# Transposes of the projected columns spread singly between the dense products of the next tile

## The chip, the cores and the metric

The kernel runs on one core of a Trainium2 chip. The metric is the device time of one execution, in microseconds; the number given for a kernel is the median over runs. The profile is one further execution, recorded by the hardware profiler.

## The reference

One step of a hybrid decoder layer over 1024 prompt tokens and 32 sample tokens (8 sequences of 4), model width 1024, all in float32. The part that matters here is the combined input projection and what is done with its columns:

```
proj = rms_norm(x) @ w_in                 # 1056 rows x 4624 columns
z, xbc, dt_raw, uv = split(proj)          # 1024, 1536, 16, 2048 columns
xbc_act = silu(conv(xbc) + conv_b)        # causal convolution over the tokens, 4 taps
y = ssd_scan(x, dt, a, b_in, c_in)        # 8 chunks of 128 tokens, 16 heads, state kept
y_ssm = group_rms_norm(y * silu(z))
u, v = split(gelu(uv)); y_sg = u * (sg_w @ rms_norm(v) + sg_b)
mix = concat(y_ssm, y_sg) @ w_out
```

A mixture of experts (32 experts, top 2 within the chosen group) and a final norm follow. They aren't touched.

## The kernel before, in words

Five engines run their own instruction streams and meet through semaphores; each stream is strictly in order. TensorE does all products, ScalarE (ACT) takes results out of PSUM through an activation, VectorE (DVE) does the elementwise work, GpSimd (POOL) forms the low parts of split weights and issues stores, and SyncE (SP) issues loads.

**The projection.** Its 4608 wide columns are cut into 36 tiles of 128 (`q`), the 1056 rows into three groups of 352 (`b`). A tile is computed transposed, columns on the partitions: `group(q, b)` (L518) adds up over eight blocks `k` of the model width, and each block is a triplet of products (L61, L62, L63: high by high, high by low and low by high parts of the operands), so a tile has 3 x 8 x 3 = 72 dense products into banks 0 to 2. `group` takes an optional function `between(k)`, called after each triplet; after the last one it signals `acc_ready` and then calls `between(7)`.

**The tiles in order.** Tiles 0 to 11 are the convolution's. For each of them ScalarE copies the three groups from PSUM to `raw` (L899, L901, L902), VectorE runs the four taps (`convolve`, L1190, lines L1203 and L1206), and ScalarE applies silu into `feat` (L940), raising `feat_ready`. Tiles 12 to 19 are z, which ScalarE takes straight from PSUM to `feat` (L908). Tiles 20 to 35 are eight pairs of a v and a u tile; each pair shares its time with one chunk of the scan.

**The turn.** Columns on the partitions must be stored with tokens on the partitions. `turn(q)` (L544) turns `feat` of tile q with nine transposes on TensorE (L561): eight of 128 tokens and one of the 32 sample tokens. Four go to bank 3, four to bank 4 and the last to a corner of bank 5, and each of these three parts raises `tr_psum`. Ahead of the set TensorE waits for `feat_ready` (tiles 0 to 9) or for ScalarE's last group of that tile (`acc_free`, z and v), and ahead of each part for the copy that freed its bank (`tr_free`). Tiles 10 and 11, and the u tiles, aren't turned. VectorE's `unload(q)` (L1178, copies L1185 and L1187) takes the three parts out of PSUM in order and raises `tr_free`; then GpSimd's `store_turned` (L1618) issues two stores to DRAM.

**Order around the change.** On TensorE: `products(q)` (three groups), then `turn(q - 1)`, then the next tile; the sets of tiles 0, 1 and 19 stand by themselves. On VectorE: `convolve(c)`, then `unload(c)`, then `convolve(c + 1)`, with the dt computation put in behind tiles 2 and 3 and constant tables behind tile 4. On ScalarE: the copies of tile q, the high part of a coming weight tile (`high_w`, L886), silu of tile q, then the copies of q + 1; behind tile 2 come exponentials for dt. On GpSimd: the low part of the weights (L1616), then the stores of the turned tile. In the scan loop, for chunk i, TensorE runs: first v group, products for the chunk, second and third v group with the segment sums between, first u group, the turn of v, second u group with one `diag` product (L668) after each triplet, third u group with two `diag` or two `old_times_c` (L677) after each triplet, and the state products. VectorE there unloads the turned v tile and then adds the diagonal products to y (L1369), waiting for eight `diag` each time. A `diag` product appears in the trace as two records.

Of the kernel before, what the change touches and what calls it, by code (L numbers as in the profile page):

```python
# [14 lines left out]
P = 128  # L15
D = 1024
KT = D // P
SEQ = 1024
DEC_B, DEC_S = 8, 4
TS = DEC_B * DEC_S  # L20
T = SEQ + TS
NT = SEQ // P
# [16 lines left out]
Q_Z, Q_V = 12, 20  # L39


def wait(eng, sem, value):

    if not (isinstance(value, int) and value <= 0):
        eng.wait_ge(sem, value)
# [8 lines left out]
def rows_of(t):  # L54
    return TS if isinstance(t, int) and t == NT else P


def split_product(nc, acc, parts_l, parts_r, start, stop):

    (lh, ll), (rh, rl) = parts_l, parts_r  # L60
    nc.tensor.matmul(acc, lh, rh, start=start, stop=False)  # L61
    nc.tensor.matmul(acc, lh, rl, start=False, stop=False)  # L62
    return nc.tensor.matmul(acc, ll, rh, start=False, stop=stop)  # L63
# [63 lines left out]
def front(nc, A, S, C, bank):  # L127


    with ExitStack() as ctx:  # L130
        def sem(name):
            return ctx.enter_context(nc.semaphore(name))
# [19 lines left out]
        feat = [at(f"feat{j}", FEAT_AT + 4224 * j, [P, T]) for j in range(2)]  # L152
# [84 lines left out]
        acc_ready, acc_free, feat_ready = sem("acc_ready"), sem("acc_free"), sem("feat_ready")  # L237
        feat_stored = [sem(f"feat_stored{j}") for j in range(2)]
        tr_psum, tr_free = sem("tr_psum"), sem("tr_free")
# [13 lines left out]
        yT_psum, yT_done, yT_stored, u_stored = sem("yT_psum"), sem("yT_done"), sem("yT_stored"), sem("u_stored")  # L253
# [31 lines left out]
        def turn_of(q):  # L285
            return q if q < 10 else q - 2 if q < Q_V else 18 + (q - Q_V) // 2
# [219 lines left out]
        def _(pe):  # L506
# [11 lines left out]
            def group(q, b, between=None):  # L518
                j = q % 2
                pe.wait_ge(w_split, q + 2)  # L520
                wait(pe, acc_free, 3 * (q - 1) + b + 1)
                cols = slice(b * TB, (b + 1) * TB)
                for k in range(KT):
                    last = split_product(nc, bank[b][:, 0:TB], (wh[j][:, k, :], wl[j][:, k, :]), (xh[:, k, cols], xl[:, k, cols]),
                                         start=(k == 0), stop=(k == KT - 1))
                    if between is not None and k < KT - 1:
                        between(k)
                last.then_inc(acc_ready, 1)
                if between is not None:
                    between(KT - 1)  # L530

            def products(q):
                for b in range(NB3):
                    group(q, b)

            def dt_products(b):
                pe.wait_ge(w_split, 1)
# [3 lines left out]
                    last = nc.tensor.matmul(bank[3 + b][0:HEADS, 0:TB], w_dt_hl[:, k, 0:HEADS], xl[:, k, cols], start=False, stop=(k == KT - 1))  # L541
                last.then_inc(dt_psum, 1)

            def turn(q):  # L544
                tau, j = turn_of(q), q % 2
                if q < 10:
                    pe.wait_ge(feat_ready, q + 1)
                else:
                    pe.wait_ge(acc_free, 3 * q + 3)
                for g in range(3):  # L550
                    wait(pe, tr_free, 3 * (tau - 1) + g + 1)
                    if g == 2 and q == Q_Z + 2:
                        pe.wait_ge(decay_ready, 1)
                        pe.wait_ge(cbm_ready, 1)
                    if g == 2 and q >= Q_V - 1:
                        pe.wait_ge(cbm_ready, max((q - Q_V) // 2, 0) + 2)
                    for s in range(4 if g < 2 else 1):
                        t = 4 * g + s
                        r = rows_of(t)
                        dst = bank[3 + g][:, s * P:(s + 1) * P] if t < NT else bank[5][0:TS, 384:512]  # L560
                        last = nc.tensor.transpose(dst, feat[j][:, t * P:t * P + r], C["ident"][:])  # L561
                    last.then_inc(tr_psum, 1)

            pe.wait_ge(C["const_made"], N_CONST)
            for t in range(NT + 1):
# [11 lines left out]
            for t in range(NT + 1):  # L577
                r = rows_of(t)
                last = nc.tensor.transpose(bank[6][0:r, 32 * t:32 * t + 32], dt_raw[:, rows(t)], C["ident"][0:32, 0:32])
# [5 lines left out]
            nc.tensor.matmul(bank[7][0:TS, 0:SGH * DEC_S], C["repeat"][:], sg4[:].rearrange("p h t -> p (h t)"),  # L585
                             start=True, stop=True).then_inc(dt_psum, 1)
            for q in range(3, Q_V):
                products(q)
                if q - 1 < 10 or q - 1 >= Q_Z:
                    turn(q - 1)  # L590
                if q == Q_Z + 2:
                    pe.wait_ge(setup_loaded, 16 * (N_SETUP + 8))
                    pe.wait_ge(consts_done, N_CONSTS)
                    pe.wait_ge(tr_free, 3 * turn_of(q - 1) + 3)
                    dta = dtk[0:TS, NT, HEADS:]
                    for g in range(GROUPS):
                        nc.tensor.matmul(bank[5][0:TS, TS * g:TS * (g + 1)], bct_s[:, g, :], bct_s[:, GROUPS + g, :], start=True, stop=True)
                    nc.tensor.matmul(bank[5][0:TS, 64:80], le_s[:], dta, start=True, stop=True)
                    nc.tensor.matmul(bank[5][0:TS, 96:112], gt_s[:], dta, start=True, stop=True)
                    nc.tensor.matmul(bank[5][:, 128:256], C["ones"][0:TS, :], dta_s[:].rearrange("p b h -> p (b h)"),  # L600
                                     start=True, stop=True).then_inc(cb_psum, 1)
                if q == Q_Z + 3:
                    pe.wait_ge(seg_ready, 1)
                    acc = bank[6][0:TS, :].rearrange("p (h l) -> p h l", h=HEADS)
                    nc.tensor.matmul(acc, gt_s_r[:], seg_hs[:], start=True, stop=False)
                    nc.tensor.matmul(acc, gt_s_r[:], seg_ls[:], start=False, stop=True).then_inc(seg_psum, 1)
                if q == Q_Z + 6:
                    pe.wait_ge(yd_used, 2)
                    for c, m in enumerate(("le", "ones", "gt")):
                        last = nc.tensor.matmul(bank[6][:, c * P:(c + 1) * P].rearrange("p (t h) -> p t h", h=HEADS), C[m][:],  # L610
                                                dtk[:, 0:NT, HEADS:], start=True, stop=True)
                    last.then_inc(dt_psum, 1)
                if q == Q_Z + 4:
                    pe.wait_ge(xdt_ready, 1)
                    for g in range(GROUPS):
                        pe.wait_ge(m_ready, g + 1)
                        if g == 0:
                            pe.wait_ge(seg_exp, 1)
                        for hh in range(8):
                            hd = 8 * g + hh  # L620
                            last = nc.tensor.matmul(bank[6 + g][0:TS, hh * HD:(hh + 1) * HD], Ms[:, hd, :], xdt[0:TS, hd * HD:(hd + 1) * HD],
                                                    start=True, stop=True)
                        last.then_inc(yd_psum, 1)
# [17 lines left out]
            for i in range(NT):  # L641
                qV, qU, tau = Q_V + 2 * i, Q_V + 2 * i + 1, 18 + i
# [6 lines left out]
                for g in range(GROUPS):  # L649
                    last = nc.tensor.matmul(bank[5][:, g * P:(g + 1) * P], bct[:, g, :], bct[:, GROUPS + g, :], start=True, stop=True)  # L650
                last.then_inc(cb_psum, 1)

                def sums(quarters):
                    for q in quarters:
                        if q >= 2:
                            pe.wait_ge(seg_exp, 4 * i + q)
                        acc = bank[6 + q % 2][:].rearrange("p (h l) -> p h l", h=4)
                        nc.tensor.matmul(acc, gt_r[:], seg_h[:, 4 * q:4 * q + 4, :], start=True, stop=False)
                        nc.tensor.matmul(acc, gt_r[:], seg_l[:, 4 * q:4 * q + 4, :], start=False, stop=True).then_inc(seg_psum, 1)

                def diag(hd):
                    g, hh = hd // 8, hd % 8
                    if hd == 0:
                        pe.wait_ge(xdt_ready, i + 2)
                    if hh == 0:
                        pe.wait_ge(m_ready, 4 * i + 2 * g + 4)
                        pe.wait_ge(seg_exp, 4 * i + 4 + g)
                    out = nc.tensor.matmul(bank[6 + g][:, hh * HD:(hh + 1) * HD], M[:, hd, :], xdt[:, hd * HD:(hd + 1) * HD],  # L668
                                           start=True, stop=True)
                    if hh == 7:  # L670
                        out.then_inc(yd_psum, 1)
# [33 lines left out]
                sums((0, 1))  # L705
                group(qV, 2)
                sums((2, 3))
                group(qU, 0)
                wait(pe, yT_done, 2 * i)
                turn(qV)  # L710
                group(qU, 1, diag)
                group(qU, 2, second_half)
                pe.wait_ge(xdtE_ready, i + 2)
                for g in range(GROUPS):
# [104 lines left out]
            for g in range(3):  # L819
                for k in range(16 if g < 2 else 13):  # L820
                    for a in range(GROUP):
                        out_step(g, k, a)
                    if g == 0:
                        if k == 8:
                            turn_y(NT - 1, y)
                        if k == 7:
                            pe.wait_ge(sv_used, 2 * GROUP)
                            pe.wait_ge(yob_used, DEC_B)
                            for c in range(KT):
                                last = nc.tensor.transpose(bank[6 + c // 4][0:TS, (c % 4) * P:(c % 4 + 1) * P], yoT_s[:, c, :], C["ident"][:])  # L830
# [1452 lines left out]
```

## Time and profile before

| | us |
|---|---|
| median of 3 runs | 1536.56 (1534.11 to 1536.9) |
| the profiled execution | 1535.41 |
| its span, first to last instruction | 1533.6 |
| TensorE busy (share of the span) | 1426.4 (93%) |
| TensorE weight loads | 1238.1 (81%) |
| VectorE | 1070.7 (70%) |
| ScalarE | 780.4 (51%) |
| GpSimd | 537.5 (35%) |

Busy time counts the instructions of an engine without its waits. Matmuls are pipelined: a record of a product lasts longer than the step to the next one, so the spacing of start times tells what a product costs. The granted clock of TensorE is 1.00 at 2.4 GHz and 0.50 at 1.2 GHz. The convolution tiles lie between about 40 and 200 us of the span, z to 292, the scan loop from there to 591; the output projection with the routing follows, and from 870 on the experts.

### The profile page before, as it was taken

To read this page: it belongs to the slowest core of one execution; us is meant where nothing else is said; L and a number is where in the kernel's file an instruction comes from. 1 tells how busy PE (TensorE), PEld (TensorE's weight loads), DVE (VectorE), ACT (ScalarE), POOL (GpSimd) and SP (SyncE) were. 2 spreads that over 40 slices of the span, in tenths; PEclk is the share of its full clock that TensorE was granted. 3 is DMA by queue.
4 is the path that set the end of the run, shared out by engine and by line. 5 is a ranking of instruction groups with operands and counts; after the bars stand their busy time and mean duration, and the time that the engine had idled before them with its cause. 6 is when DMAs were issued, how large, how long until landed. Compare 5 with 4: busy or idle time off the path is not lost. (4 is left out here: it accounts for less than half of the span.)

```text
span 1533.6 us, 22480 instructions
## 1 busy us (share of the span) xinstructions
PE 1426.4 (93%) x7643; PEld 1238.1 (81%) x7643; DVE 1070.7 (70%) x1410; ACT 780.4 (51%) x1051; POOL 537.5 (35%) x344
## 2 busy tenths in 40 slices
PE   6999999999999997899999579999999999999955
PEld 5999999999999996788777458788888888888842
DVE  5687722466656555444643569999999999999936
ACT  5342222333333333344432448777777777777714
POOL 1323333644444441575643015333127222111111
PEclk9999999999999999899999679999999999999977
DMA  5222333354444447677453669999999999999867
GB/s 193 70 70 84 127 104 94 99 167 137 135 135 135 135 142 246 221 227 226 154 172 111 226 233 389 391 389 375 382 374 376 383 374 376 373 372 373 306 248 292
DMA packets 166994, 361.10 MB, mean 235 GB/s; under 512 B 20820, under 2 KB 50516, under 8 KB 166932
## 3 DMA queue, kind: packets, MB, share of 16 engines
q1 hardware_dynamic: 151364, 322.37, 58.7%
q0 software_dynamic: 15568, 37.87, 7.2%
q8 instruction: 42, 0.69, 0.2%
q14 instruction: 20, 0.16, 0.0%
HBM read 316.52 MB, written 59.64 MB: 245 GB/s over the span
## 5 line engine op out<-in xcount | busy, mean ns | idle before, releaser
L61 PE MATMUL bank<-xh,wh 128*128 128x352 f32 x864 | 295.7, 342 | 2.9 <-ACT raw L899 2.9
L63 PE MATMUL bank<-xh,wl 128*128 128x352 f32 x864 | 279.2, 323 | 0.0
L62 PE MATMUL bank<-xl,wh 128*128 128x352 f32 x864 | 278.8, 323 | 0.0
L1915 ACT CAST wg_h<-wg 128x1024 fp32r<-128x1024 f32 x124 | 131.2, 1058 | 99.9 <-DMA wu<-in_w_up 59.8
L1830 POOL DMA_INDIRECT scratch_picked<-yb,dst x32 | 92.7, 2896 | 242.4 <-DVE yb L2002 242.4
L2008 DVE TENSOR_TENSOR wg_l<-wg,wg_h 128x1024 fp32r<-128x1024 f32 x128 | 156.2, 1220 | 26.0 <-ACT wu_h L1916 24.8
L61 PEld LDWEIGHTS bank<-xh,wh 128*128 128x128 f32 x864 | 163.7, 189 | 7.4 <-issue 5.5
L1665 POOL TENSOR_TENSOR wol<-wo,woh 128x1024 fp32r<-128x1024 f32 x48 | 120.8, 2525 | 131.2 <-ACT woh L989 131.1
L62 PEld LDWEIGHTS bank<-xl,wh 128*128 128x128 f32 x864 | 164.3, 190 | 2.9 <-issue 1.9
L63 PEld LDWEIGHTS bank<-xh,wl 128*128 128x128 f32 x864 | 163.4, 189 | 0.0
L2009 DVE TENSOR_TENSOR wu_l<-wu,wu_h 128x1024 fp32r<-128x1024 f32 x128 | 155.8, 1217 | 0.0
L2021 DVE TENSOR_TENSOR wd_l<-wd,wd_h 128x1024 fp32r<-128x1024 f32 x128 | 148.2, 1217 | 1.5 <-ACT wd_h L1922 1.2
L1922 ACT CAST wd_h<-wd 128x1024 fp32r<-128x1024 f32 x128 | 131.1, 1057 | 22.6 <-DMA wd<-in_w_down 18.5
L1616 POOL TENSOR_TENSOR wl<-w,wh 128x1024 fp32r<-128x1024 f32 x36 | 87.7, 2435 | 156.0 <-ACT wh L886 155.8
L1916 ACT CAST wu_h<-wu 128x1024 fp32r<-128x1024 f32 x124 | 130.3, 1051 | 0.0
L908 ACT ACTIVATE feat<-bank 128x352 f32<-128x352 f32 x72 | 33.4, 465 | 181.6 <-PE bank L63 181.3
L1185 DVE COPY stage<-bank 128x512 f32<-128x512 f32 x52 | 33.5, 686 | 123.5 <-PE bank L561 123.5
L61 PE MATMUL bank<-wg_h,xh_blk 128*128 128x512 f32 x256 | 103.5, 404 | 3.8 <-DVE xl_blk L2015 3.7
L61 PE MATMUL bank<-wd_h,hT_h 128*128 128x512 f32 x256 | 103.1, 403 | 3.8 <-DVE hT_l L2025 3.8
L62 PE MATMUL bank<-wd_l,hT_h 128*128 128x512 f32 x256 | 100.4, 392 | 0.0
L63 PE MATMUL bank<-wg_h,xl_blk 128*128 128x512 f32 x256 | 100.4, 392 | 0.0
L62 PE MATMUL bank<-wg_l,xh_blk 128*128 128x512 f32 x256 | 100.4, 392 | 0.0
(390 smaller groups left out, 3217.5 us busy)
## 6 DMA issues: line engine op xcount, KB each, us to landing
wg<-in_w_gate SPq DMA_DIRECT2D x128, 512.0 KB, 6.2
wu<-in_w_up SPq DMA_DIRECT2D x128, 512.0 KB, 11.8
wd<-in_w_down SPq DMA_DIRECT2D x128, 512.0 KB, 11.9
wo<-in_w_out SPq DMA_DIRECT2D x48, 512.0 KB, 4.7
w<-in_w_in_tiles SPq DMA_DIRECT2D x36, 512.0 KB, 3.6
yy<-scratch_picked SPq DMA_DIRECT2D x8, 1024.0 KB, 13.3
scratch_xb<-stage POOLq DMA_DIRECT2D x10, 512.0 KB, 4.0
xb<-scratch_xb SPq DMA_DIRECT2D x8, 640.0 KB, 4.4
```

What stands on the lines that cost most here:

```text
L61: nc.tensor.matmul(acc, lh, rh, start=start, stop=False)
L62: nc.tensor.matmul(acc, lh, rl, start=False, stop=False)
L63: return nc.tensor.matmul(acc, ll, rh, start=False, stop=stop)
L1616: nc.gpsimd.tensor_tensor(wl[q % 2][:], w[q % 2][:], wh[q % 2][:].bitcast(F32), ALU.subtract).then_inc(w_split, 1)
L1665: nc.gpsimd.tensor_tensor(wol[n % 3][:], wo[n % 3][:], woh[n % 3][:].bitcast(F32), ALU.subtract).then_inc(w_split, 1)
L1830: pool.indirect_dma_start(out=S["picked"], out_offset=bass.IndirectOffsetOnAxis(ap=dst[:], axis=0), in_=yb[:], in_offset=None, bounds_chec ...
L1915: nc.scalar.copy(wg_h[:, s, :], wg[:, s, :])
L1916: nc.scalar.copy(wu_h[:, s, :], wu[:, s, :]).then_inc(gu_high, 1)
L1922: nc.scalar.copy(wd_h[:, p, :], wd[:, p, :]).then_inc(down_high, 1)
L2008: nc.vector.tensor_tensor(wg_l[:, s, :], wg[:, s, :], wg_h[:, s, :].bitcast(F32), ALU.subtract)
L2009: nc.vector.tensor_tensor(wu_l[:, s, :], wu[:, s, :], wu_h[:, s, :].bitcast(F32), ALU.subtract).then_inc(gu_split, 1)
L2021: nc.vector.tensor_tensor(wd_l[:, p, :], wd[:, p, :], wd_h[:, p, :].bitcast(F32), ALU.subtract).then_inc(down_split, 1)
```

## The change

The nine transposes of a set become nine separate steps. `turn_step(q, t)` holds the waits that stood ahead of the set (at t = 0), those ahead of each part (at t = 0, 4, 8), one transpose, and the signal after transposes 3, 7 and 8. `turn_steps(q, k)` does step k, and for k = 7 the steps 7 and 8.

For tiles 2 to 9 and 12 to 18 the steps of tile q - 1 are called from the third group of tile q, one after each triplet. In the scan loop the steps of the v tile move from ahead of the second u group into it, each behind the `diag` product of that triplet. Nothing else is edited.

```diff
-            def products(q):
+            def products(q, turned=None):
                 for b in range(NB3):
-                    group(q, b)
+                    group(q, b, None if turned is None or b < 2 else lambda k: turn_steps(turned, k))
+
+            def turn_steps(q, k):
+                for n in (k,) if k < KT - 1 else (k, k + 1):
+                    turn_step(q, n)
...
-            def turn(q):
+            def turn_step(q, t):
                 tau, j = turn_of(q), q % 2
-                if q < 10:
-                    pe.wait_ge(feat_ready, q + 1)
-                else:
-                    pe.wait_ge(acc_free, 3 * q + 3)
-                for g in range(3):
+                g, at_end = min(t // 4, 2), t in (3, 7, 8)
+                if t == 0:
+                    if q < 10:
+                        pe.wait_ge(feat_ready, q + 1)
+                    else:
+                        pe.wait_ge(acc_free, 3 * q + 3)
+                if t % 4 == 0:
                     wait(pe, tr_free, 3 * (tau - 1) + g + 1)
...
-                    for s in range(4 if g < 2 else 1):
-                        t = 4 * g + s
-                        r = rows_of(t)
-                        dst = bank[3 + g][:, s * P:(s + 1) * P] if t < NT else bank[5][0:TS, 384:512]
-                        last = nc.tensor.transpose(dst, feat[j][:, t * P:t * P + r], C["ident"][:])
-                    last.then_inc(tr_psum, 1)
+                r = rows_of(t)
+                dst = bank[3 + g][:, (t % 4) * P:(t % 4 + 1) * P] if t < NT else bank[5][0:TS, 384:512]
+                out = nc.tensor.transpose(dst, feat[j][:, t * P:t * P + r], C["ident"][:])
+                if at_end:
+                    out.then_inc(tr_psum, 1)
+
+            def turn(q):
+                for t in range(NT + 1):
+                    turn_step(q, t)
...
             for q in range(3, Q_V):
-                products(q)
-                if q - 1 < 10 or q - 1 >= Q_Z:
-                    turn(q - 1)
+                products(q, q - 1 if q - 1 < 10 or q - 1 >= Q_Z else None)
...
+                def first_half(k):
+                    diag(k)
+                    if k == 0:
+                        wait(pe, yT_done, 2 * i)
+                    turn_steps(qV, k)
+
                 group(qU, 0)
-                wait(pe, yT_done, 2 * i)
-                turn(qV)
-                group(qU, 1, diag)
+                group(qU, 1, first_half)
                 group(qU, 2, second_half)
```

## Rows read from the trace of the kernel before

**Rows 1.** Table by stage: stretch, length, busy (instructions) of PE, PEld, DVE, ACT, POOL; PEclk; DMA.

```profile
100.00:150.00 50.00, 50.00 (x328) 49.84 (x327) 41.09 (x70) 13.32 (x24) 15.95 (x12) 1.00 0.29 86
```

**Rows 2.** TensorE's groups by line, 0 to 850 us: count, busy, mean ns, idle before.

```profile
L561 PE MATMUL bank<-ident,feat 128*128 128x128 f32 x208 | 27.0, 273 | 0.0
```

**Rows 3.** TensorE's timeline over one convolution tile: start us, us, what.

```profile
124.80 0.33 PE L63 MATMUL bank<-xh,wl 128*128 128x352 f32 x1
124.97 1.15 PE L561 MATMUL bank<-ident,feat 128*128 128x128 f32 x9
...
126.28 0.32 PE L63 MATMUL bank<-xh,wl 128*128 128x352 f32 x1
...
137.25 0.33 PE L63 MATMUL bank<-xh,wl 128*128 128x352 f32 x1
137.41 1.15 PE L561 MATMUL bank<-ident,feat 128*128 128x128 f32 x9
```

**Rows 4.** Timelines of VectorE and ScalarE in the same tile.

```profile
125.67 1.29 DVE L1185 COPY stage<-bank 128x512 f32<-128x512 f32 x2 [2.55 <-PE bank L561]
126.88 0.27 DVE L1187 COPY stage<-bank 32x128 f32<-32x128 f32 x1
...
127.27 4.21 DVE L1203 TENSOR_SCALAR conv<-raw,cw 128x1024 f32<-128x1024 f32 x2
...
125.49 0.20 ACT L902 COPY raw<-bank 128x32 f32<-128x32 f32 x1
...
135.44 1.18 ACT L940 ACTIVATE feat<-conv,cb 128x1056 f32<-128x1056 f32 x1 [8.82 <-DVE conv L1206]
```

**Rows 5.** TensorE's timeline in the scan loop: diag records between triplets of dense products.

```profile
427.40 0.33 PE L668 MATMUL bank<-xdt,M 128*128 128x64 f32 x2
...
428.11 0.33 PE L668 MATMUL bank<-xdt,M 128*128 128x64 f32 x2
...
396.89 0.55 PE L668 MATMUL bank<-xdt,M 128*128 128x64 f32 x4
...
397.82 0.56 PE L668 MATMUL bank<-xdt,M 128*128 128x64 f32 x4
```

**Rows 6.** Timelines of TensorE and ScalarE around tiles 3 and 4.

```profile
87.05 0.63 PE L61 MATMUL bank<-xh,wh 128*128 128x352 f32 x1 [2.92 <-ACT raw L899]
...
100.06 1.14 PE L561 MATMUL bank<-ident,feat 128*128 128x128 f32 x9
...
86.47 0.79 ACT L899 COPY raw<-bank 128x352 f32<-128x352 f32 x2
...
95.08 1.18 ACT L940 ACTIVATE feat<-conv,cb 128x1056 f32<-128x1056 f32 x1 [5.15 <-DVE conv L1206]
```

**Rows 7.** Timelines of VectorE and ScalarE at tile 10.

```profile
177.08 1.21 DVE L1203 TENSOR_SCALAR conv<-raw,cw 128x1024 f32<-128x1024 f32 x2
...
184.22 1.18 ACT L940 ACTIVATE feat<-conv,cb 128x1056 f32<-128x1056 f32 x1 [7.79 <-DVE conv L1206]
```

**Rows 8.** TensorE's timeline behind two other stops.

```profile
224.90 0.28 PE L597 MATMUL bank<-bct_s 128*32 128x32 f32 x4 [1.18 <-DVE stage L1187]
...
595.75 0.47 PE L61 MATMUL bank<-woh,yTh 128*128 128x512 f32 x1 [1.48 <-issue]
```

**Rows 9.** Table by stage behind three stops; PEclk is the third number from the end.

```profile
88.00:89.00 1.00, 1.00 (x5) 1.00 (x5) 1.00 (x3) 0.98 (x2) 0.29 (x1) 0.50 0.84 234
...
227.00:228.00 1.00, 1.00 (x5) 1.00 (x4) 0.00 (x0) 0.00 (x0) 1.00 (x2) 0.50 0.97 274
596.00:597.00 1.00, 1.00 (x6) 0.78 (x6) 0.96 (x3) 0.47 (x1) 0.00 (x0) 1.00 1.05 401
```

**Rows 10.** VectorE's timeline in the scan loop.

```profile
432.79 0.69 DVE L1369 TENSOR_TENSOR y<-y,bank 128x512 f32<-128x512 f32 x1 [4.67 <-PE bank L668]
...
436.43 0.69 DVE L1369 TENSOR_TENSOR y<-y,bank 128x512 f32<-128x512 f32 x1 [0.66 <-PE bank L668]
...
402.99 0.19 DVE L1376 COPY yoT_s<-bank 128x32 f32<-128x32 f32 x1 [2.24 <-PE bank L677]
```

## The prediction

> **What bounds the kernel now.** I began with the table by stage: between 100 and 150 us, in the convolution stage, TensorE is busy for all 50 us, at a granted clock of 1.00 [rows 1]. VectorE is busy for 41.1 us there, so it is not far behind. The list of costliest lines shows the transposes with no idle time ahead of them and a mean of 273 ns, which is latency and not spacing [rows 2]; so I read spacing from start times. In TensorE's timeline of one convolution tile, the last dense product starts at 124.80, the transposes at 124.97, and the next transposes at 137.41: a period of 12.44 us [rows 3]. From the third product of the tile (126.28) to the last (137.25) there are 69 steps, 10.97 / 69 = 0.159 us each [rows 3]. So 72 products take 11.45 us and the nine transposes 12.44 - 11.45 = 0.99, 0.11 us each. TensorE waits for nothing in this cycle.
>
> Next, what runs beside it. Transposes let VectorE copy the turned tile out (125.67, last piece at 126.88); then it convolves the tile that TensorE has just finished (first tap 127.27); then ScalarE turns that into feat (135.44, for 1.18, so to 136.62) [rows 4]. The transposes of this feat are issued at 137.41 [rows 3]. So feat is ready only 0.8 us ahead of its use. That is the number on which all the rest hangs.
>
> **Part 1, the transposes among the dense products: 0.** The change keeps all instructions: 208 full transposes, eight to a set, so 26 sets of nine [rows 2], of which 23 move (8 convolution, 7 z, 8 v; the two first and the last z set stay in a block). What does a small matrix product cost between dense ones? The v stage already has such: with two records of diag between triplets of products the pattern repeats every 428.11 - 427.40 = 0.71 us, with four every 397.82 - 396.89 = 0.93 us [rows 5]. Three products are 0.477, so two records cost 0.23 and four 0.45: 0.11 to 0.12 each, however few stand together, and the same as in the block of nine. Nothing is hidden by setting them singly. The lower bound is the transpose's share of columns, 128 of 352 of 0.159 = 0.058; the upper is one dense step, 0.159. I take 0.11, since two patterns and the block agree on it. A saving of nothing, then, for z and v. A rule speaks against me here: the Trainium skill, page "TensorE: Matmul & The Clock Gate", section "Step-by-step: what each phase is for", says that TensorE pulls the next weight load ahead, so that it runs during the current matmul. By that rule a transpose between dense products would cost only its own columns, and the sum would be lower by the rival A below; the diag rows do not bear it out, since there the dense load behind a short product has too little to hide behind.
>
> **Part 2, the feature is asked for earlier: a new wait in the convolution stage.** The transposes of tile q-1 used to come after the third group of tile q; now the first comes after the first triplet of that group, so the wait for feat comes 7 triplets (21 x 0.159 = 3.3 us) earlier, against 0.8 us of slack. Behind that wait stand all dense products of the group, as TensorE works in order.
>
> The new cycle, from x, the start of a tile's last dense product. Set T7 and T8 (the last two transposes) now follow it. In the old cycle the first copy starts 0.70 behind the first transpose, about 0.38 behind the fourth, and the second copy 0.60 later [rows 3, 4]. Now the first copy is done during the group, and the second starts about 0.38 behind T7, at x + 0.55, where it was at x + 1.47: the chain begins 0.92 earlier. Its other input, ScalarE's last piece of the tile (125.49 + 0.20, x + 0.9), is there in time for the tap at x + 1.55 [rows 4]. The rest of the chain keeps its length, so feat is ready at 136.62 - 0.92 = x + 10.9, and with 0.1 for the signal TensorE goes on at x + 11.0. It got there at 0.159 + 2 x 0.11 + 51 x 0.159 = x + 8.5. **It stands for 2.5 us.** After it come 7 transposes (0.77) and 20 steps (3.18) to the next x: x' = x + 14.95 against 12.45 now. That repeats for the transposes of tiles 4 to 9: 6 x 2.5 = 15.0 us.
>
> Tiles 2 and 3 differ. TensorE already stood 2.92 us at 87.05, for ScalarE's copy at 86.47, behind exponentials that the change doesn't move; a stop of about 2 us ahead of it is swallowed [rows 6]. Then feat of tile 3 (95.08 + 1.18 = 96.26) holds the next group: x = 96.4 + 3.95 = 100.3, against 99.90 now (0.16 ahead of 100.06) [rows 6]: 0.4 us. Where the stage is left, 7 of 9 transposes of tile 9 are already done, which pay nothing further: -0.8. Sum 15.0 + 0.4 - 0.8 = **14.6 us**. The upper bound of a stop is 3.3 + 0.1, if the copies come no sooner; the lower comes from the convolution itself: from first tap to ScalarE it takes 135.44 - 127.27 = 8.17, but for one tile 184.22 - 177.08 = 7.14 [rows 4, 7]. If the shifted order falls into the shorter form each time, a stop is 1.5 and the sum 8.4. I keep 2.5, since all steady tiles have the longer form.
>
> **Part 3, the clock.** A stop can cost more than itself. After the 2.92 us stop the clock was 0.50, the 1.2 GHz level [rows 9]; from 87.05 to 100.06, 13.01 us went by for 72 products worth 11.45, so the fall cost 1.5 [rows 6]. After the set of transposes and a stop of only 1.18 at 224.90 it also fell to 0.50 [rows 8, 9]. Yet behind a stop of 1.48 at 595.75, with dense work ahead of it, it was 1.00 [rows 8, 9]. A stop of 2.5 behind dense work lies between these; I take a fall for three of the six: +4.5 (bounds 0 and 7 x 1.5 = 10.5). The fall at 224.90 has about one chance in two to vanish, since seven transposes leave the stretch without dense work: -0.8.
>
> **Part 4, z and v.** In z, ScalarE's last third of the tile before is done at the start of the next one, so the wait placed earlier is still met. VectorE's copy and POOL's store behind it come up to 1 us sooner, and nobody waits for either. In v, the set goes from ahead of the second group to inside it, so its wait for ScalarE comes no sooner. VectorE is delayed: its copies now follow the last diag, about 1 us ahead of the addition at 432.79, while the next addition has 0.66 of idle time, so y is up to 0.4 late [rows 10]. Nothing on TensorE asks for it: VectorE then stands 2.24 us until the old state's products are done [rows 10]. I cost it at nothing; uncovered it would be 8 x 0.4 = 3.2. No SP load is moved past another; POOL's store queue keeps its order.
>
> **Sum.** 14.6 + 4.5 - 0.8 = 18.3 us. The profiled execution took 1535.4 (span 1533.6), 1.2 below the median of 1536.56; the change is put on the median: 1554.9, say **1555 us**.
>
> **The rivals.** The main case (late feature, with few or many falls): 0.85. A, transposes cost only their columns, 0.058: saves 0.052 for each of 135 in z and v and 42 on the new cycle (7 in 6 tiles), 9.2 in all: 1555 - 9 = 1546, slower still; against it the diag rows; 0.05. B, the other side: transposes are nearly free between dense products, because each short product and its load vanish beside its neighbours. Then 135 x 0.11 = 14.9 and 42 x 0.11 = 4.6 come off, the clock holds, and 14.6 - 19.5 = -4.9 gives 1532. It decides from a saving of 14.6 / 177 = 0.08, a price under 0.03 each, with no falls; no row speaks for it, and against it stands every spacing read above; 0.04. C, the wait does not bite, since the chain is shorter than read or the stop takes time that is lost elsewhere anyway: 1536.6, no change; against it speak 3.3 us of earlier asking and 1.7 of slack at best; 0.03. D, the copies come no sooner, stops of 3.4: 6 x 0.9 = 5.4 more, 1560; 0.03.
>
> **How the numbers follow.** Range: low, the shorter convolution and no fall, 1536.6 + 8.4 = 1545; high, 14.6 + 10.5 = 25.1, 1562. That holds the main case but for a tail, and A and D. B gives faster 0.04, C same 0.03, the rest slower 0.93 (within 0.2%, 3 us, is about what a measurement of this kernel can tell from no change).
>
> **What would show it.** Waits of TensorE at the transposes, released by ScalarE's feat, six of about 2.5 us and a period near 15 us in the convolution stage; the z and v periods as before; some half-clock stretches behind the stops; the copy of the second half about 0.4 behind T7. If TensorE never waits for feat, or triplets with one transpose repeat in under 0.55 us, I am wrong.

## The result and the profile after

The changed kernel takes 1550.6 us (median of 4 runs, 1549.7 to 1552.9) against 1535.34 us for the kernel before in runs beside it: a ratio of 1.0100, 95% interval 1.0084 to 1.0116. That is 15.3 us slower, inside the range of 1545 to 1562 and below the forecast of 1555. The profiled execution of the changed kernel took 1552.9 (span 1551.2), the longest of its runs, 17.6 above the profiled span of before; what follows is told in those two spans.

Where the 17.6 us arose is seen in the table by stage. The stretches end at the same events in both kernels, to half a us: the last piece of tile 11 leaves PSUM; the first products of the scan loop; the last ones of it; the end of the long wait of the output projection. The columns are those of [rows 1]. First the kernel before, then the changed one:

```profile
0.00:188.00 188.00, 171.96 (x1090) 165.38 (x1091) 137.38 (x226) 70.46 (x132) 55.05 (x61) 0.98 0.33 111
188.00:297.30 109.30, 108.12 (x711) 106.39 (x710) 29.59 (x41) 30.89 (x47) 43.97 (x30) 0.98 0.30 92
297.30:589.70 292.40, 289.64 (x1825) 269.22 (x1824) 176.66 (x226) 109.47 (x168) 130.50 (x64) 1.00 0.42 140
589.70:618.00 28.30, 15.58 (x74) 12.25 (x72) 14.08 (x21) 12.66 (x17) 7.04 (x3) 0.90 0.85 303
```

```profile
0.00:208.00 208.00, 178.37 (x1087) 168.06 (x1088) 138.57 (x226) 69.99 (x130) 55.16 (x61) 0.98 0.30 100
208.00:316.20 108.20, 107.25 (x713) 104.62 (x712) 29.60 (x41) 31.36 (x49) 44.05 (x30) 1.00 0.30 95
316.20:605.00 288.80, 286.25 (x1824) 266.08 (x1823) 174.54 (x226) 109.41 (x168) 130.37 (x64) 1.00 0.43 141
605.00:635.00 30.00, 15.66 (x74) 12.30 (x72) 14.18 (x21) 12.86 (x17) 7.15 (x4) 0.86 0.83 289
```

Up to the first of these events 20 us are lost (20.5 from the rows of the event itself), all but about 0.6 of it in the convolution stage: the first silu already starts 0.6 later in this execution, ahead of any set that moved. Only 6.4 of the 20 is busy time of TensorE, the rest is idle. The z stage gained about 1; in it the clock fell once in the execution of before (the 0.98 in its row) and not in this one. The scan loop gained 3.6, and the stretch behind it, with the wait of the output projection, lost 1.7. The rest of the kernel is 0.6 longer. The list of TensorE's waits (line waited, releaser, total, times, longest) names the loss:

```profile
PE bank L565 <- ACT feat L951: 16.5, 8, 2.2
...
PE bank L61 <- POOL wol L1676: 10.9, 1, 10.9
...
PE bank L61 <- ACT raw L910: 0.6, 1, 0.6
```

L565 is the transpose and L951 the silu that fills feat. Eight waits, one for each of tiles 2 to 9; before, the transposes had no wait for feat at all [rows 2]. No other line of waits has to do with the moved transposes, so the earlier waits in z are met. The wait for ScalarE's copy that stood at 2.92 [rows 6] is down to 0.6, so most of the first stop, 2.0 us, was swallowed there.

TensorE's timeline shows the new cycle. These are the first transposes of tiles 4 to 9, as [rows 3] showed two of before:

```profile
112.50 0.33 PE L565 MATMUL bank<-ident,feat 128*128 128x128 f32 x1 [2.22 <-ACT feat L951]
...
127.43 0.33 PE L565 MATMUL bank<-ident,feat 128*128 128x128 f32 x1 [2.22 <-ACT feat L951]
...
143.92 0.33 PE L565 MATMUL bank<-ident,feat 128*128 128x128 f32 x1 [2.10 <-ACT feat L951]
...
158.85 0.33 PE L565 MATMUL bank<-ident,feat 128*128 128x128 f32 x1 [2.22 <-ACT feat L951]
...
175.33 0.33 PE L565 MATMUL bank<-ident,feat 128*128 128x128 f32 x1 [2.20 <-ACT feat L951]
...
191.80 0.33 PE L565 MATMUL bank<-ident,feat 128*128 128x128 f32 x1 [2.09 <-ACT feat L951]
```

The steps are 14.93, 16.49, 14.93, 16.48 and 16.47 us, against 12.44 before. Two lengths, 1.55 us apart. The table by stage shows what goes with the longer one. Behind the stop at 127.43 the clock falls to 0.50 within 2 us (as in [rows 9]), and the tile behind the stop at 112.50 has no such stretch (whether the fall makes the difference is put to the test below):

```profile
113.00:114.00 1.00, 1.00 (x8) 0.96 (x8) 0.06 (x2) 0.15 (x1) 0.00 (x0) 1.00 0.06 16
127.00:128.00 1.00, 0.57 (x4) 0.57 (x5) 0.00 (x0) 1.00 (x3) 0.00 (x0) 1.00 0.00 0
128.00:129.00 1.00, 1.00 (x8) 0.91 (x6) 0.00 (x0) 0.07 (x1) 0.00 (x0) 0.73 0.00 0
129.00:130.00 1.00, 1.00 (x6) 0.93 (x5) 0.00 (x0) 0.00 (x0) 0.00 (x0) 0.50 0.00 0
130.00:131.00 1.00, 1.00 (x5) 0.97 (x4) 0.53 (x1) 0.00 (x0) 0.00 (x0) 0.50 0.00 0
```

The chain beside it, in the tile whose last dense product starts at 116.55 (the counterpart of [rows 4]); the last two transposes of the tile before start at 116.71:

```profile
117.02 0.69 DVE L1196 COPY stage<-bank 128x512 f32<-128x512 f32 x1 [1.62 <-PE bank L565]
117.63 0.27 DVE L1198 COPY stage<-bank 32x128 f32<-32x128 f32 x1
...
118.02 4.21 DVE L1214 TENSOR_SCALAR conv<-raw,cw 128x1024 f32<-128x1024 f32 x2
...
126.20 1.17 ACT L951 ACTIVATE feat<-conv,cb 128x1056 f32<-128x1056 f32 x1 [7.83 <-DVE conv L1217]
```

The second copy begins 0.47 behind the last dense product and silu ends at 127.37; the transpose follows at 127.43, 10.9 us behind the last dense product. VectorE and ScalarE are no slower than before; TensorE only asks too early.

One part of this chain is longer than its work. In VectorE's list of groups for 100 to 190 us the first tap has one row for its 32 sample columns, and a later tap of as many columns has another; beside them stands what GpSimd does in the tile above:

```profile
L1214 DVE TENSOR_SCALAR conv<-raw,cw 128x32 f32<-128x32 f32 x6 | 21.3, 3543 | 0.0
...
L1217 DVE SCALAR_TENSOR_TENSOR conv<-raw,cw,conv 128x32 f32<-128x32 f32 x17 | 4.1, 239 | 0.0
...
119.79 2.41 POOL L1627 TENSOR_TENSOR wl<-w,wh 128x1024 fp32r<-128x1024 f32 x1
```

The 32 columns take 3.54 us in the first tap and 0.24 in the later ones. In this tile the first tap ends at 122.23 (118.02 + 4.21), when GpSimd's subtraction for the weights ends (122.20), in the kernel before at 131.48 and 131.44. At tile 10 the first tap takes 1.21 instead of 4.21 [rows 7], and the chain there is 1.0 us shorter. So part of the stop may come from GpSimd's order; no run moved that subtraction, and it stays open.

In the scan loop, TensorE's timeline shows where the gain is (as [rows 5]):

```profile
443.84 0.33 PE L675 MATMUL bank<-xdt,M 128*128 128x64 f32 x2
444.00 0.28 PE L565 MATMUL bank<-ident,feat 128*128 128x128 f32 x1
...
444.61 0.33 PE L675 MATMUL bank<-xdt,M 128*128 128x64 f32 x2
```

Triplet, diag and transpose repeat every 0.77 us. Without the transpose it was 0.71 [rows 5], so here the transpose costs 0.06. In z the transposes stand alone between triplets, 227.25 and 227.85 being two of them:

```profile
227.25 0.27 PE L565 MATMUL bank<-ident,feat 128*128 128x128 f32 x1
227.28 0.41 PE L61 MATMUL bank<-xh,wh 128*128 128x352 f32 x1
227.85 0.27 PE L565 MATMUL bank<-ident,feat 128*128 128x128 f32 x1
```

0.60 less 0.477 for the triplet is 0.12, what each cost in its block (0.11) or a little more.

### The profile page after: what moved, and what is told of

It reads as the page before. It is cut to its first block and busy times, and to the rows that moved or that the text cites. A ratio compares the mean times of both kernels' runs of the same rounds, so it can differ in the third digit from the quotient of the medians.

```text
span 1551.2 us, 22480 instructions
## 1 busy us (share of the span) xinstructions
PE 1429.3 (92%) x7643; PEld 1236.7 (80%) x7643; DVE 1070.6 (69%) x1410; ACT 780.4 (50%) x1051; POOL 524.7 (34%) x344
## 5 line engine op out<-in xcount | busy, mean ns | idle before, releaser
L61 PE MATMUL bank<-xh,wh 128*128 128x352 f32 x864 | 304.6, 352 | 0.6 <-ACT raw L910 0.6
L1841 POOL DMA_INDIRECT scratch_picked<-yb,dst x32 | 85.6, 2675 | 251.4 <-DVE yb L2013 251.4
```

What stands on the lines that cost most here:

```text
L1841: pool.indirect_dma_start(out=S["picked"], out_offset=bass.IndirectOffsetOnAxis(ap=dst[:], axis=0), in_=yb[:], in_offset=None, bounds_chec ...
```

## The experiments

All edits are to the changed kernel. Each was compared with the kernel before on the same chip.

**Convolution in blocks again.**

```diff
-                products(q, q - 1 if q - 1 < 10 or q - 1 >= Q_Z else None)
+                products(q, q - 1 if q - 1 >= Q_Z else None)
+                if q - 1 < 10:
+                    turn(q - 1)
```

> The convolution tiles turn in blocks of nine again; z and v keep the single transposes. Theory (the loss is the wait for feat in the convolution stage): no wait of TensorE for feat, a tile period of 12.45 us there, and the whole below the kernel before by what z and v showed in the changed kernel: 8 chunks x 0.4 = 3.3 in v, and 1 to 2 where the fall at the first chunk products no longer comes: about 1531 us against 1535. Rival (single transposes cost time everywhere, and the convolution stage lost by that too): z and v would bring nothing or lose, 1535 or above.

Measured: 1532.5 us against 1536.18, ratio 0.9973 (0.9964 to 0.9982). No wait for feat, 12.45 us from one tile's silu to the next. So the whole loss belongs to the convolution tiles, and the rest of the change is a gain.

**Only v spread.**

```diff
-                products(q, q - 1 if q - 1 < 10 or q - 1 >= Q_Z else None)
+                products(q)
+                if q - 1 < 10 or q - 1 >= Q_Z:
+                    turn(q - 1)
```

> Only the v sets are spread; convolution and z turn in blocks. Theory: chunk period 36.7 against 37.1 us, 3.3 us in all, 1532 us against 1535. Against the run with z spread too, this tells what z is worth: by theory 0.06 us lost for each set of nine, and the fall of the clock behind the z tile 13 that vanished, 1 to 2 us. Rival: the chunk period follows from the later start of the scan loop and not from the order of transposes and diag, then it stays at 37.1 and the time at 1535.

Measured: 1532.9 us, ratio 0.9982 (0.9973 to 0.9991). In its trace the transposes of y, once per chunk, stand a chunk apart at

```profile
444.57 1.09 PE L647 MATMUL bank<-ident,y 128*128 128x128 f32 x8 [0.31 <-DVE y L1333]
...
481.25 1.09 PE L647 MATMUL bank<-ident,y 128*128 128x128 f32 x8 [0.31 <-DVE y L1333]
```

36.68 us. The same two marks of before give 37.10:

```profile
446.96 1.09 PE L638 MATMUL bank<-ident,y 128*128 128x128 f32 x8 [0.31 <-DVE y L1320]
...
484.06 1.09 PE L638 MATMUL bank<-ident,y 128*128 128x128 f32 x8 [0.33 <-DVE y L1320]
```

So v is worth 3.3 us with no change ahead of it, and z is worth nothing that these runs can tell (1532.5 with, 1532.9 without). The 1 to 2 us that I had put down to the vanished fall at the chunk products are not a gift of z: in this run z turns in blocks, the stop of 1.18 us is there as in [rows 8], and the clock stays at 1.00. The two other runs below with z in blocks show no fall there either, so that fall comes and goes between executions.

**Start later in the group, behind triplet 5.**

```diff
-                for n in (k,) if k < KT - 1 else (k, k + 1):
+                late = {5: (0, 1, 2), 6: (3, 4, 5), 7: (6, 7, 8)}
+                for n in late.get(k, ()) if q < 10 else (k,) if k < KT - 1 else (k, k + 1):
```

> In the convolution tiles the nine transposes begin behind triplet 5 instead of triplet 0, three behind each of the last three; z and v as in the changed kernel. Theory: TensorE asks for feat 15 products, 2.4 us, later, with one transpose more behind the tile before, so the stop of 2.2 us falls to 0.1 or less, and the time to that of the kernel with convolution blocks, 1531 to 1532 us. Rival (breaking the dense row or the split copy-out is what costs, not the date of the wait): a period of 14 us or more stays, 1545 and above.

Measured: 1534.2 us, ratio 0.9982 (0.9973 to 0.9992). No wait for feat in the list, and silu to silu 12.51 us:

```profile
124.00 1.18 ACT L952 ACTIVATE feat<-conv,cb 128x1056 f32<-128x1056 f32 x1 [7.93 <-DVE conv L1218]
136.51 1.18 ACT L952 ACTIVATE feat<-conv,cb 128x1056 f32<-128x1056 f32 x1 [7.94 <-DVE conv L1218]
```

The row of dense products is broken three times in each tile, and it costs next to nothing. The date of the wait is what counts. The time is 2 us above what was expected, and 1.7 above the run with convolution blocks. Six periods explain 0.4 of that; in the two profiles 1.8 us of the difference lie behind the output projection's wait, in code that neither edit touches, and the cause wasn't looked for.

**Start behind triplet 3.**

```diff
...
+                late = {3: (0, 1), 4: (2, 3), 5: (4, 5), 6: (6,), 7: (7, 8)}
...
```

The loop below it reads as in the edit before.

> In the convolution tiles the nine transposes begin behind triplet 3 instead of 0 and still end behind the last; z and v as in the changed kernel. Theory: TensorE asks for feat nine products, 1.43 us, later, and feat comes at the same distance behind the tile as before, so the stop is 2.2 - 1.4 = 0.8 us and the period 14.93 - 1.43 = 13.5. Over the kernel before that is 6 x 1.05 = 6.3 us, less 0.8 and less 3.3 in v: about 1538 us. Rival (any wait inside the group breaks the row and costs the same, or the clock makes most of the loss): near the changed kernel's 1550, or near 1532 with no stop.

Measured: 1537.6 us, ratio 1.0014 (1.0004 to 1.0025). Silu to silu takes 13.48 us, and the stop is there, smaller:

```profile
123.26 1.18 ACT L952 ACTIVATE feat<-conv,cb 128x1056 f32<-128x1056 f32 x1 [7.83 <-DVE conv L1218]
136.74 1.18 ACT L952 ACTIVATE feat<-conv,cb 128x1056 f32<-128x1056 f32 x1 [7.83 <-DVE conv L1218]
...
137.97 0.44 PE L566 MATMUL bank<-ident,feat 128*128 128x128 f32 x2 [0.77 <-ACT feat L952]
```

The three starts make a scale: asked 1.43 us later, the stop is 1.4 smaller; asked 2.4 later, it is gone. The clock stays at 1.00 in the stretch: none of the five stops of 0.65 to 0.78 us was followed by a fall here, nor the one of 1.50 at tile 4.

**A shorter chain.** The fourth tap of the convolution is left out, so that part of the computation is not done.

```diff
-                for k in range(CONV_K):
+                for k in range(CONV_K - 1):
...
-                        if k < CONV_K - 1:
+                        if k < CONV_K - 2:
```

> The changed kernel with the fourth tap of the convolution left out for all tiles (that part of the computation is not done). Theory (the stop is what the chain copy-out, taps, silu needs beyond two groups and a triplet): VectorE's chain is shorter by one tap, 1.3 us, so the stops fall from 2.2 to 0.9 us and the period to 13.6; no fall of the clock or fewer, near 1540 us. Rival (the stop is set by the copy-out behind T7 or by ScalarE's order): stops of 2.2 remain.

Measured: 1536.6 us in a single run, and waits of 0.85:

```profile
107.26 0.33 PE L565 MATMUL bank<-ident,feat 128*128 128x128 f32 x1 [0.85 <-ACT feat L951]
...
120.84 0.33 PE L565 MATMUL bank<-ident,feat 128*128 128x128 f32 x1 [0.87 <-ACT feat L951]
```

The period is 13.58 us, one tap (1.35) below 14.93. So the cycle time of the changed stage is VectorE's and ScalarE's chain, no longer TensorE's 72 products. I had expected 1540; the six periods fell as forecast, and with no fall of the clock the rest follows: 6 x 1.13 = 6.8, less 0.8 and 3.3, is 2.7 above the kernel before. It came in 1 above; one run can't tell what the rest is.

**Work in the place of the stop.** 13 products more ahead of the wait, into a bank that nobody reads.

```diff
             def turn_steps(q, k):
+                if k == 0 and 4 <= q < 10:
+                    for n in range(13):
+                        nc.tensor.matmul(bank[6][:, 0:TB], wh[(q + 1) % 2][:, 0, :], xh[:, 0, 0:TB], start=True, stop=True)
```

> The changed kernel with 13 dense products more ahead of the wait in each of the six steady convolution tiles, into a bank nobody reads: 2.07 us of work in the place of a stop of 2.2. Theory (half of the tiles pay 1.55 us more because the clock falls in the stop): all six periods become 14.9 us, the clock stays 1.00 there, and the time falls by about 4.6 to 1546 us although work was added. Rival (the long tiles of 16.5 us have another cause): periods of 16.5 remain, 1550 to 1553 us; if the added work lies on the path, 1563.

Measured: 1546.8 us, ratio 1.0070 (1.0057 to 1.0084), 3.8 less than the changed kernel's 1550.6 (4.6 by the two ratios, each against the kernel before beside it). In TensorE's timeline the stop has shrunk to 0.15 behind the added row:

```profile
124.64 2.24 PE L539 MATMUL bank<-xh,wh 128*128 128x352 f32 x13
127.04 0.33 PE L568 MATMUL bank<-ident,feat 128*128 128x128 f32 x1 [0.15 <-ACT feat L954]
```

All six periods are 14.9 to 15.0, and the table by stage has the clock at 1.00 throughout. Two of its rows, over one tile each:

```profile
115.00:130.00 15.00, 14.85 (x96) 14.40 (x95) 9.98 (x15) 3.33 (x6) 4.00 (x3) 1.00 0.24 72
130.00:145.00 15.00, 14.85 (x96) 14.40 (x95) 9.97 (x14) 3.33 (x6) 3.99 (x3) 1.00 0.25 72
```

The kernel does 78 products more and is faster. One trace without a fall could be chance, since falls come and go; but all five runs lie within 1.3 us, and their mean granted clock is 0.966 to 0.967, where the four of the changed kernel have 0.962 to 0.963. So the long tiles were the clock's, and the rest of the loss is the chain's.

**The transpose ahead of diag.** Only v is spread, and the order in each triplet is turned round.

The other part of the edit, which puts convolution and z back into blocks, is that of the run with only v spread.

```diff
...
                 def first_half(k):
-                    diag(k)
                     if k == 0:
                         wait(pe, yT_done, 2 * i)
                     turn_steps(qV, k)
+                    diag(k)
```

> Only the v sets are spread, and each transpose stands ahead of the diag product of its triplet instead of behind it. Theory (a transpose is cheap because it directly follows the two diag records: 0.06 instead of 0.11): ahead of diag it follows a dense product, the triplet repeats every 0.82 us instead of 0.77, the chunk period is 37.1 as before, and the time 1535 to 1536. Rival (three records in a row are cheap in any order): 0.77 and 36.7, 1532 to 1533.

Measured: 1535.8 us against 1535.6, ratio 0.9999 (0.9990 to 1.0008). Two triplets of it:

```profile
463.11 0.27 PE L565 MATMUL bank<-ident,feat 128*128 128x128 f32 x1
463.22 0.33 PE L677 MATMUL bank<-xdt,M 128*128 128x64 f32 x2
...
463.92 0.27 PE L565 MATMUL bank<-ident,feat 128*128 128x128 f32 x1
464.03 0.33 PE L677 MATMUL bank<-xdt,M 128*128 128x64 f32 x2
```

The triplet repeats every 0.81 us instead of 0.77, the chunk period is 37.09 again, and the gain of v is gone. The same three records cost 0.04 to 0.05 less with the transpose last: the whole gain of v hangs on that order.

**Only the convolution spread.**

```diff
-                products(q, q - 1 if q - 1 < 10 or q - 1 >= Q_Z else None)
+                products(q, q - 1 if q - 1 < 10 else None)
+                if q - 1 >= Q_Z:
+                    turn(q - 1)
...
-                group(qU, 1, first_half)
+                wait(pe, yT_done, 2 * i)
+                turn(qV)
+                group(qU, 1, diag)
```

> Only the convolution tiles' sets are spread; z and v turn in blocks. Theory (three parts that add up): the changed kernel and 3.3 us of v on top, z worth nothing: 1553 to 1554 us, 18 over the kernel before, made of six periods of 14.9 or 16.5. Rival (part of the late start is made good in z or the scan): 1550 or less.

Measured: 1555.4 us against 1535.6, ratio 1.0125 (1.0109 to 1.0141), 19.8 slower where 18 was expected. In its trace five of the seven steps from silu to silu between tiles 2 and 9 are about 16.5 us long and two 14.9, so more falls than in the changed kernel's profile. Behind the stops of tiles 4 to 9 the clock fell five times in six, where it fell three times there. The first stop, at tile 2, shows it most plainly: as long in both executions, followed by a fall in this one and by none in the other. First this run, then the changed kernel:

```profile
81.52 0.33 PE L565 MATMUL bank<-ident,feat 128*128 128x128 f32 x1 [2.01 <-ACT feat L955]
...
83.00:84.00 1.00, 1.00 (x5) 1.00 (x4) 0.00 (x0) 0.98 (x2) 0.00 (x0) 0.50 0.00 0
```

```profile
82.56 0.33 PE L565 MATMUL bank<-ident,feat 128*128 128x128 f32 x1 [2.00 <-ACT feat L951]
...
83.00:84.00 1.00, 1.00 (x9) 0.96 (x8) 0.00 (x0) 0.99 (x2) 0.00 (x0) 1.00 0.00 0
```

The chunk period, with v in blocks, is 37.09. The parts add up within what the falls vary: 19.8 less 3.3 is 16.5, and the changed kernel lost 15.3.

## Why the prediction was right, step by step

**The slack and the wait** were right, almost to the tenth. Forecast: second copy 0.55 behind the last dense product, feat at 10.9, TensorE on at 11.0, a period of 14.95. In the trace: 0.47, 10.8, 10.9 and 14.93. The stop of 2.5 is 2.4 when counted from the last product's step (124.88 + 0.16 to 127.43); the list of waits reads 2.2, because it counts from the end of that product's record (124.88 + 0.33). The 0.1 us for the signal, for which the prediction shows no row, was 0.06. The conv-only run shows where the loss is; the scale of starts and the shorter chain show that it is this wait and no other cost of breaking the row. One figure can mislead: 3.3 us of earlier asking leaves out the seven transposes (0.77) that no longer stand ahead of the wait. Counted from the last dense product, TensorE asked 12.6 us behind it before (124.80 to 137.41) and is there 8.5 behind it now, 4.1 earlier. The prediction's sum had that right; its rival C, with 3.3 against 1.7, had not.

**Tiles 2 and 3** were right in kind: the stop at tile 2 took the place of most of the old one, 2.92 down to 0.6. The size was off: the last dense product behind them starts at 101.62 instead of 99.90, which is 1.1 later without the 0.6 of the start, where 0.4 was forecast. The prediction left the feature of tile 3 at its old date, and its silu came 0.7 later.

**The clock** was right in what a fall costs, 1.55 us against 1.5, and the run with added products shows that the stops bring the falls. That there were three in six was luck: the three was a guess between two rows, the conv-only profile has five in the same six, and what decides it wasn't found.

**The convolution sum** in the profiles: six periods give 3 x 14.93 + 3 x 16.48 = 94.2 against 6 x 12.45 = 74.7, so 19.5, which is 15.0 + 4.5 as forecast. With 1.1 for tiles 2 and 3 and the 0.8 won where the stage is left, as forecast (21.2 us late at the last dense product of tile 10, 20.5 behind the set that follows), it is 19.8 against a forecast of 19.1.

**What failed is part 1, and part 4 with it: v costed at nothing.** I gave a transpose behind diag the price of any short product, 0.11, from patterns of two and four diag records and the block. Its price is 0.06, and with that the scan loop gained 3.3 to 3.6 us that I had not put into the sum. 18.3 less 3.3 is 15.0, and 15.3 was measured; that these come so close is in part luck. The profile, with the three falls of the sum, is 17.6 slower and not 15.3: the longer stretch behind the scan loop (1.7), the 0.6 of the start and 0.6 at the end, none of them forecast, hide part of v's gain there. The median run is 2.3 shorter than that, perhaps with fewer falls, which no trace shows. The rows I used showed diag behind diag and transpose behind transpose, and none showed a transpose behind diag. VectorE's delay there cost nothing, as forecast: TensorE's wait for y is 0.31, as before (the marks of the run with only v spread). For z the price of 0.11 was right (0.12).

**Rival A**, the transposes at the price of their own columns, fell for z and held nearly in v, where 0.058 had been the lower bound. The rule of the Trainium skill ("TensorE: Matmul & The Clock Gate", "Step-by-step: what each phase is for") that the next weight load is pulled ahead of the running matmul agrees with v's 0.06 at most; the trace doesn't bear it out for z, where a lone transpose is no cheaper than in a block: 0.12. B, C and D fell: the transposes weren't free and the clock did not hold, the wait did bite, and the copies did come sooner.

**Not forecast and not settled:** the wait of the output projection for the split weights grew from 9.5 to 10.9 in the changed kernel's profile. In the other runs it reads 7.7 to 10.5, and differs between kernels with the same scan loop (8.2 with convolution blocks, 10.5 with the added products); no run was made for it.

## What to carry to other kernels

Before work is moved earlier on an engine, read how long ahead of its old place its input was ready: here 0.8 us, and 0.9 more from the earlier copy-out, against 4.1 us of earlier asking, in a cycle that then closes through two other engines and repeats for each tile. Where a dense row has to wait, the stop may cost more than its own length, since the clock can fall behind it; work that nobody needs can then be cheaper than standing. The part of such a change that pays can be small and elsewhere: with the convolution left in blocks, the same edit beat the kernel before, 1532.5 us and a ratio of 0.9973 (0.9964 to 0.9982).

## What the runs showed of the hardware that I had not expected

A transpose on TensorE costs 0.06 us directly behind two records of a 64-column float32 product, and 0.10 to 0.12 behind a dense product or another transpose. Why the order matters was not found. Two stops of TensorE of the same length (2.0 us), at the same place of the program, were followed by a fall of the clock in one execution and by none in another. And 78 products of 352 columns put into the stops made the kernel 3.8 us faster.
